# A third unnormalised panel in the differential layer, and norm gain and shift moved between VectorE and ScalarE

**Trace summary.** The page is one execution under the profiler, slowest core; times in us unless marked ns, Lnnn a source line. Parts: engine busy times, 40 slices in busy tenths (PEclk is TensorE's granted clock), DMA queues, the critical chain, the costliest instruction groups (busy, mean ns, idle before and its releaser), DMA issues.

```text
span 3522.6 us, 54260 instructions
## 1 busy us (share of the span) xinstructions
PE 3319.7 (94%) x20704; PEld 3051.4 (87%) x20704; DVE 1955.6 (56%) x2902; ACT 1170.8 (33%) x1850; POOL 64.8 (2%) x48
## 2 busy tenths in 40 slices
PE   7899999999989998999999888999999987999999
PEld 4776688999987775999999766899999887999999
DVE  4233356666365665685853545676663787633333
ACT  3244433111144554421112434331111586411111
POOL 1211000000000000000000000000000000000000
PEclk9999999999999998999999999999999998999999
DMA  5211125343221110253522200143432221222222
GB/s 193 57 46 37 39 81 182 126 161 126 76 69 43 43 42 17 60 202 104 186 85 66 68 18 18 54 154 127 163 123 69 75 60 44 64 78 72 77 72 77
DMA packets 443966, 304.23 MB, mean 86 GB/s; under 512 B 12483, under 2 KB 422726, under 8 KB 442822
## 3 DMA queue, kind: packets, MB, share of 16 engines
q1 hardware_dynamic: 433508, 293.75, 26.8%
q10 hardware_dynamic: 10338, 8.88, 0.8%
HBM read 298.49 MB, written 4.10 MB: 86 GB/s over the span
## 4 chain that ended last, share of the span: by engine, by line
PE 84%; ACT 6%; DVE 5%; issue 2%; DVEq 1%; ACTq 1%; DMA 1%; SPq 0%
PE psB L317 30%; PE psA L317 29%; PE psD L317 7%; PE psC L380 3%; PE psA L361 3%; PE psC L333 2%; PE psB L361 2%; PE psC L372 2%; ACT work L1553 1%; PE psD L859 1%; ACTq L1555 1%; ACT h_hi L1556 1%; PE psA L915 1%; DVE work L2587 1%; ACT work L419 1%
## 5 line engine op out<-in xcount | busy, mean ns | idle before, releaser
L1595 ACT ACTIVATE w_hi<-raw 128x1024 fp32r<-128x1024 f32 (+1 forms) x315 | 326.4, 1037 | 1118.6 <-PE psB L317 749.5
L2188 DVE TENSOR_TENSOR w_lo<-raw,w_hi 128x1024 fp32r<-128x1024 f32 (+1 forms) x315 | 375.7, 1194 | 292.8 <-ACT w_hi L1595 292.1
L317 PE MATMUL psA<-act_hi,w_hi 128*128 128x320 f32 x1600 | 373.6, 315 | 24.2 <-DVE w_lo L2188 14.9
L317 PE MATMUL psB<-act_hi,w_hi 128*128 128x320 f32 x1600 | 370.0, 312 | 9.9 <-DVE w_lo L2188 9.9
L317 PE MATMUL psA<-act_hi,w_lo 128*128 128x320 f32 x1600 | 373.1, 315 | 0.0
L317 PE MATMUL psB<-act_hi,w_lo 128*128 128x320 f32 x1600 | 371.9, 315 | 0.0
L317 PE MATMUL psA<-act_lo,w_hi 128*128 128x320 f32 x1600 | 369.2, 312 | 0.0
L317 PE MATMUL psB<-act_lo,w_hi 128*128 128x320 f32 x1600 | 368.1, 312 | 0.0
L2218 DVE SCALAR_TENSOR_TENSOR work<-work,silu_c 128x1024 f32<-128x1024 f32 x252 | 312.6, 1282 | 12.0 <-issue 0.5
L317 PEld LDWEIGHTS psA<-act_hi,w_hi 128*128 128x128 f32 x1600 | 274.0, 192 | 30.2 <-issue 20.0
L317 PEld LDWEIGHTS psB<-act_hi,w_hi 128*128 128x128 f32 x1600 | 275.5, 192 | 10.7 <-issue 10.7
(11 more groups left out here) (366 smaller groups left out, 5483.5 us busy)
## 6 DMA issues: line engine op xcount, KB each, us to landing
raw<-in_w_ffn_in SPq DMA_DIRECT2D x176, 512.0 KB, 3.8
work<-in_w_mod SPq DMA_DIRECT2D x144, 512.0 KB, 6.2
raw<-in_w_ffn_out SPq DMA_DIRECT2D x64, 512.0 KB, 4.0
raw<-in_w_ffn_out SPq DMA_DIRECT2D x32, 384.0 KB, 3.4
raw<-in_diff_w_in SPq DMA_DIRECT2D x24, 512.0 KB, 3.8
work<-in_w_mod SPq DMA_DIRECT2D x8, 1024.0 KB, 7.3
raw<-in_w_mod SPq DMA_DIRECT2D x16, 512.0 KB, 4.0
tables<-in_w_mod SPq DMA_DIRECT2D x16, 512.0 KB, 4.6
```

Of the source, the lines that this page charges most:

```text
L317: last = nc.tensor.matmul(out[:, b, 0:half], w[slot][:, kt * cols + c0:kt * cols + c0 + P], r[:, o:o + half], start=(kt == 0 and p == 0), ...
L1595: nc.scalar.activation(w_hi[s][:, 0:n], raw[s][:, 0:n], ACT.Copy).then_inc(hi_done, 1)
L2188: nc.vector.tensor_tensor(w_lo[s_][:, 0:n], raw[s_][:, 0:n], w_hi[s_][:, 0:n].bitcast(F32), ALU.subtract).then_inc(split_done, 1)
```

**Timings so far.**

| what | value |
|---|---|
| median of 3 runs | 3522.38 us (3516.85 to 3526.53) |
| profiled execution, its own time | 3524.33 us |
| span of its profile | 3522.6 us |
| PE busy | 3319.7 us (94%) |
| DVE busy | 1955.6 us (56%) |
| ACT busy | 1170.8 us (33%) |
| chain that ended last | PE 84%, ACT 6%, DVE 5% |
| mean granted PE clock | 0.972 |

**Computes.**

```python
def rmsnorm(x, g):
    xf = x.astype(jnp.float32)
    y = xf * lax.rsqrt(jnp.mean(xf * xf, axis=-1, keepdims=True) + EPS)
    return (y * g.astype(jnp.float32)).astype(x.dtype)
...
def diff_mixer(h, w_in, g_qk, lam, g_sub, w_o, lambda_init, ctx):
    b, s, _ = h.shape
    q, k, v = jnp.split(h @ w_in, 3, axis=-1)
    q = rmsnorm(q.reshape(b, s, DIFF_HEADS, 2, DIFF_HD), g_qk[0])
    k = rmsnorm(k.reshape(b, s, DIFF_HEADS, 2, DIFF_HD), g_qk[1])
    v = v.reshape(b, s, DIFF_HEADS, 2 * DIFF_HD)
    ...
    q = apply_rope(q, cos, sin)
    keys = jnp.concatenate([ctx[0], apply_rope(k, cos, sin)], axis=1)
...
        h = rmsnorm(x, g_norm1[l]) * (1.0 + mod[:, 1]) + mod[:, 0]
        out, ctx_tensors = token_mixer(l, h, ctx)
        x = x + mod[:, 2] * out
        h = rmsnorm(x, g_norm2[l]) * (1.0 + mod[:, 4]) + mod[:, 3]
        x = x + mod[:, 5] * swiglu(h, w_ffn_in[l], w_ffn_out[l])
```

**Modification.**

- In every norm DVE now multiplies `x` by the gain and by `rms` in one scalar_tensor_tensor, in two pieces (128 and 512 tokens). ACT adds the shift and rounds to the high part in one activation for each piece, without the drain and the separate rounding copy. DVE makes the low part as (scaled row + shift) - high part, again in two pieces.
- In norm 0 the eight multiplications by `rms`, which stood ahead of the first modulation, are now in the norm's own loop, since they need the gain.
- In layer 1 `first_panels` computes three panels: query, key and also value of head 0, the last into psB. Steps of head 0's chain are called between tiles of these panels on PE (`then`) and between tiles of the norm on ACT and DVE (the steps of `norm`). PE starts the query panel of head 1 before head 0's scores (4 tiles of it), and `head(h0, ..., first=True)` no longer does these 4.
- Waits on `rescaled` are numbered through `rescales`, as layer 1 now rescales three panels.

Left out of the diff below are the same renumbering in layers 2 and 3.

```diff
--- before.py
+++ after.py
@@ -44,6 +44,7 @@
 MRING = 6
 MUNITS = 6 * KT
 TILE_UNITS = 3
+FIRST_PANELS = [0, 2, 3, 2, 2, 2, 2, 2]
 LAMBDA_INIT = 0.8 - 0.6 * math.exp(-0.3)


@@ -581,6 +582,10 @@

             return (h_hi, h_lo) if n % 2 else (act_hi, act_lo)

+        def rescales(n):
+
+            return sum(FIRST_PANELS[m] for m in range(1, n))
+
         def shift_product(k, cond):

             return small[:, 48 + 2 * k + cond:49 + 2 * k + cond]
@@ -901,12 +906,15 @@
             LRU_PE.open(pe)
             pe.sem_inc(late_pairs_turned, 1)

-            def first_panels(n, tiles):
+            def first_panels(n, tiles, then={}):

                 hi, lo = gained_rows(n)
                 for k, (out, slot, split) in enumerate(tiles):
                     pe.wait_ge(split_done, split)
-                    pe.wait_ge(x_done, x_tiles[0] - 1 + k)
+                    if k < 2:
+                        pe.wait_ge(x_done, x_tiles[0] - 1 + k)
+                    elif k < 4:
+                        pe.wait_ge(rescaled, rescales(n) + k - 1)
                     for kt in range(KT):
                         pe.wait_ge(xg_done, (n - 1) * KT + kt + 1)
                         for p, (w, r) in enumerate(((w_hi, hi), (w_hi, lo), (w_lo, hi))):
@@ -915,10 +923,14 @@
                                 last = nc.tensor.matmul(out[:, b, 0:cols], w[slot][:, kt * P:(kt + 1) * P],
                                                         r[:, o:o + cols], start=(kt == 0 and p == 0),
                                                         stop=(kt == KT - 1 and p == 2))
+                        if (k, kt) in then:
+                            then[k, kt]()
                         if k == 0 and kt == 3:
                             pe.wait_ge(square_done, (n + 1) * KT)
                             sum_rows(psC, ones, [square_sum], TH).then_inc(sums_done, 1)
                     last.then_inc(gemm_done, 1)
+                    if k in then:
+                        then[k]()

             def late_wide():

@@ -1166,13 +1178,13 @@
                     def project_head(h, j, part):
                         if part[0] == 0:
                             pe.wait_ge(split_done, phases["diff"].of_head(h, j, 3))
-                        last = products(pe, psB if h is h0 else psD, (2, 0, 1)[j], KT, P, 0, h_hi, h_lo, 0, T, TH, part,
-                                        fresh=2 if h is h0 else None)
+                        last = products(pe, psD, (2, 0, 1)[j], KT, P, 0, h_hi, h_lo, 0, T, TH, part,
+                                        fresh=2 if h is h1 and j == 0 else None)
                         if part[-1] == KT - 1:
                             last.then_inc(gemm_done, 1)

                     def gq(h, k0, k1):
-                        if k0 == 0 and h is not h0:
+                        if k0 == 0 and h is not h1:
                             acts.wait(pe, "evv", h.last())
                         project_head(h, 0, range(k0, k1))

@@ -1182,7 +1194,7 @@
                         project_head(h, 1, range(k0, k1))

                     def gv(h, k0, k1):
-                        if k0 == 0 and h is not h0:
+                        if k0 == 0:
                             acts.wait(pe, "evk", h)
                         project_head(h, 2, range(k0, k1))

@@ -1228,11 +1240,13 @@

                     def head(h, more, first=False):

-                        n = h.next()
+                        n = h1 if first else h.next()
                         prep = (lambda step, *k: step(n, *k)) if more else (lambda step, *k: None)
-                        prep(gq, 0, 1)
+                        if not first:
+                            prep(gq, 0, 1)
                         turned_v(h)
-                        prep(gq, 1, 4)
+                        if not first:
+                            prep(gq, 1, 4)
                         acts.wait(pe, "v", h)
                         pe_turned(pe, A, h, 0, d_probs)
                         scores(h, 2)
@@ -1273,18 +1287,14 @@
                         pe_output(pe, A, pv, h, dV[h.k % 2], d_PT, d_PTp)
                         prep(scores, 1)

-                    h0 = Head(0, 0)
-                    first_panels(2, [(psD, 2, phases["diff"].first + 1), (psA, 0, phases["diff"].first + 2)])
-                    ssq(h0)
-                    gv(h0, 0, 2)
-                    acts.wait(pe, "rsq", h0)
-                    rotq(h0)
-                    gv(h0, 2, 4)
-                    ssk(h0)
-                    gv(h0, 4, 6)
+                    h0, h1 = Head(0, 0), Head(0, 1)
+                    first = phases["diff"].first
+                    first_panels(2, [(psD, 2, first + 1), (psA, 0, first + 2), (psB, 1, first + 3)],
+                                 {(1, 5): lambda: ssq(h0), (2, 1): lambda: rotq(h0), (2, 5): lambda: ssk(h0)})
+                    gq(h1, 0, 2)
                     acts.wait(pe, "rsk", h0)
                     rotk(h0)
-                    gv(h0, 6, 8)
+                    gq(h1, 2, 4)
                     kturn(h0)
                     acts.wait(pe, "kcache", h0)
                     acts.wait(pe, "evv", h0)
...
@@ -1549,12 +1559,9 @@
                 for kt in range(KT):
                     act.wait_ge(scaled_done, n * KT + kt + 1)
                     for cond, (t0, t1) in enumerate(((0, NCTX), (NCTX, T))):
-                        s_ = source[:, kt * T + t0:kt * T + t1]
-                        nc.scalar.activation(s_, s_, ACT.Identity, bias=mod_col(layer, 3 * which, kt, cond),
-                                             scale=gains[:, cond * KT + kt:cond * KT + kt + 1])
-                    act.drain()
-                    nc.scalar.activation(hi[:, kt * T:(kt + 1) * T], source[:, kt * T:(kt + 1) * T],
-                                         ACT.Copy).then_inc(h_hi_done, 1)
+                        o = slice(kt * T + t0, kt * T + t1)
+                        last = nc.scalar.activation(hi[:, o], source[:, o], ACT.Identity, bias=mod_col(layer, 3 * which, kt, cond))
+                    last.then_inc(h_hi_done, 1)
                     if kt in steps:
                         steps[kt]()
                 act.wait_ge(h_done, (n + 1) * KT)
@@ -1571,7 +1578,7 @@

             def taken(n, k, out, sq=None, func=ACT.Identity):

-                act.wait_ge(rescaled, 2 * (n - 1) + k + 1)
+                act.wait_ge(rescaled, rescales(n) + k + 1)
                 for f, o in ((ACT.Square, sq), (func, out)):
                     if o is not None:
                         for cond, (t0, t1) in enumerate(((0, NCTX), (NCTX, T))):
@@ -1772,10 +1779,10 @@
                         pes.wait(act, "ssk", h)
                         acts.mark(rstd(act, dsq_k, psC, 64, TH), "rsk")

-                    def evv(h, ps=psD):
+                    def evv(h):
                         act.wait_ge(gemm_done, phases["diff"].of_head(h, 2, 3))
                         dves.wait(act, "k", h)
-                        acts.mark(nc.scalar.activation(halves(dvt, TH), ps[:, :, 0:TH], ACT.Copy), "evv")
+                        acts.mark(nc.scalar.activation(halves(dvt, TH), psD[:, :, 0:TH], ACT.Copy), "evv")

                     def kout(h):
                         act.wait_ge(outs_done, h.at(32, 32))
@@ -1857,16 +1864,15 @@
                     def first_query():
                         acts.mark(taken(2, 0, dq_t[0], dsq_q), "evq")

-                    norm(2, {2: first_query})
-                    cached(h0)
-                    rsq(h0)
-                    acts.mark(taken(2, 1, dk_t[0][:, 0:T], dsq_k), "evk")
-                    rsk(h0)
-                    high(Head(0, 1), 0)
+                    def first_key():
+                        acts.mark(taken(2, 1, dk_t[0][:, 0:T], dsq_k), "evk")
+
+                    norm(2, {0: first_query, 1: lambda: high(Head(0, 1), 0), 2: lambda: rsq(h0), 3: lambda: cached(h0),
+                             4: first_key, 6: lambda: rsk(h0)})
                     kout(h0)
                     high(Head(0, 1), 1)
                     kcache(h0)
-                    evv(h0, psB)
+                    acts.mark(taken(2, 2, dvt), "evv")
                     exp(h0, 0)
                     head(h0, True, True)
                     head(Head(0, 1), True)
...
@@ -2128,10 +2134,6 @@
                 add_squares(x[:, kt * T:(kt + 1) * T], square0, square_sum0)
                 dve.drain()

-            dve.wait_ge(rstd_done, 1)
-            for kt in range(KT):
-                nc.vector.tensor_tensor(first_scaled[:, kt * T:(kt + 1) * T], x[:, kt * T:(kt + 1) * T], first_rms,
-                                        ALU.mult).then_inc(scaled_done, 1)
             pes.wait(dve, "lam")
             dves.mark(nc.vector.tensor_copy(neg_lambda, psC[:, 1, 0:1]), "lamall")
             dve.wait_ge(first_mod_turned, 1)
@@ -2275,20 +2277,25 @@
                 source = scaled if n else first_scaled
                 hi, lo = plain_rows(n)
                 lead = 2
```

(40 more changed lines are left out.)

**After the run.** The kernel needs nearly the same time, 0.30% less.

The changed kernel took 3509.80 us (median of 6 runs, 3507.97 to 3515.15), the kernel before 3522.09 us (median of 6 runs on the same chips). The ratio is 0.9970, with a 95% interval of 0.9960 to 0.9981: 12.3 us faster, by more than the noise, but well under half of the 28.5 us forecast. It lies above the range of 3485 to 3508.

The account below looks back on a forecast made before the run. The prediction took PE's waits in the norms for the chain through ACT and DVE as the bound, with DVE replacing ACT as pacer. Norms 17.5 + norm 0 1 + layer 1 10 = 28.5 us, giving 3494 us, between 3485 and 3508.

Parts of the forecast that it names:

- norm 0 gives perhaps 1 us: In norm 0, the first norm: the change was to save perhaps 1 us; no reason was stated.
- Norms 3 to 7: These five norms stand on the path; with DVE pacing instead of ACT each saves 3.5 us, 17.5 us together.
- 16.8 forecast: Norm length with DVE pacing: 8 x 1.84 = 14.7 us, plus one rescale (0.9) and one weight remainder (1.2).
- Norm 1: In norm 1: no gain, because PE waits for modulation weights there until 558 us.
- 5 x 3.5: Norms 3, 4, 5, 6 and 7: each 3.5 us less than 20.3 us, 17.5 us in all.
- Layer 1, start of the scores: Layer 1: value panel fills PE's hole, head 0's chain runs beside the norm; scores start near 1061, 8 us earlier.
- DVE's terms in the forecast: Layer 1, from 1033.0: norm 14.7, rescales 2.7, weight remainder 1.2, norms 1.8, rotations 4.2, stalls behind ACT 2 us.
- Layer 1, the four query tiles done ahead: Layer 1: four tiles of head 1's query panel (3.6 us) done early; 2 us counted, since they filled waits in head 0.

**Why the prediction was wrong.**

Main cause. The forecast of 28.5 us missed because one step of it, "norm 0 gives perhaps 1 us", had the wrong sign and a tenth of the size: put back alone, norm 0's old form made the kernel 11.2 us faster than the changed one. The eight multiplications by `rms`, which had been done before the first modulation, now run behind it, and the buffer that holds `rms` is the target of a weight load, which waits for their semaphore `scaled_done`. The load was issued at 74.7 us instead of 51.9. PE works in program order and had that load's product ahead of its first projection panel, so it stood idle for 12.4 us, and the first panel ended 11.0 us later. With only the `rms` moved to another buffer and the load's wait removed, everything else as changed, the kernel took 3495.96 us, 26.8 us under the kernel before (interval 20 to 32 us). With the same late load put alone into the kernel before, that one became 9.6 us slower (5 to 14). The prediction gave no reason for its 1 us and named no one who waits for `scaled_done`. That the 26.8 us come so near to the forecast 28.5 is in part luck, since its other terms missed by some microseconds too. Without the late load the 1 us may well have been right: the kernel with the buffer moved was 3.2 us faster than the one with norm 0's old form, but four runs of each overlap (3490.59 to 3500.03 us and 3497.36 to 3500.29).

The wait of 25.1 us stands at the load queue, and a load listed behind it in the same queue went out only at 75.1 us, after the first was released, where it had gone out at 65.9 in the kernel before. The page DMA: Bandwidth & Descriptors of the Trainium skill, section Anatomy of one DMA — SWDGE (gpsimd) path, says that any semaphore wait of a DMA happens on the issuing sequencer before dispatch. The trace agrees.

Norms 3 to 7, forecast 17.5 us. The mechanism was right. DVE took over from ACT on the chain that ended last, at 1.85 us a tile, and norm 3 took 16.85 us from first multiplication to last low part (16.8 forecast) instead of 20.3. With the old form put back in norms 1 and 3 to 7 the kernel was 18.3 us slower than the changed one (about 13 to 23). Norm 1, forecast to give nothing, gave 0.3 us (37.48 us from its first panel to the one behind it, then 37.14). In the two traces the gain at the five norms was 3.5, 3.0, 3.5, 2.1 and 3.5 us, 15.6 in all. "5 x 3.5" was too round: the new form takes 16.8 us in each, but norm 4 had taken 19.8 and norm 6 18.9.

Only 0.4 us of the 3.5 come from the pace, eight tiles at 1.85 instead of 1.90 us. The rest comes from steps of ACT that no longer stand on the chain. The old form held the rounding of a weight tile on ACT and the bias of a rescaled panel, together 3.3 us in norm 3, 2.8 in norm 4 and 1.9 in norm 6, which is the whole difference between them. It also held 1.8 us, beyond the pace of eight tiles, in which the first and the last tile pass from engine to engine. The new form holds 1.9 us of DVE's own rescale and weight remainder instead. In norm 3 of the kernel before, two roundings lie 4.23 us apart where the bias step (L1578) stands between them, 2.3 us more than elsewhere; 1.28 us of that is an activation table load. From the chain that ended last:

```profile
1486.37 0.74 ACT act_hi L1556
1487.13 1.28 ACT L1578
1488.42 0.40 ACT work L1578
...
1490.60 0.74 ACT act_hi L1556
```

A row in two pieces costs more than in one, and this is why DVE's pace barely beats ACT's. In the changed kernel one scalar_tensor_tensor of 640 columns (L459, of another step) was followed by the next instruction after 0.79 us, the pair of 128 and 512 after 0.93 us:

```profile
1053.14 0.88 DVE L459 SCALAR_TENSOR_TENSOR work<-work,vecs 128x640 f32<-128x640 f32 x1
1053.93 1.01 DVE L2288 SCALAR_TENSOR_TENSOR work<-x,gains,work 128x128 f32<-128x128 f32 x2
1054.86 1.01 DVE L2295 SCALAR_TENSOR_TENSOR h_lo<-work,mods,h_hi 128x128 fp32r<-128x128 f32 x2
```

The page VectorE: DVE Perf Modes of the Trainium skill, section The TRN2 errata — SBUF-src ops pay a fixed extra latency per instruction, says that operations on SBUF pay a fixed cost per instruction; the 0.14 us agree with it in kind.

Layer 1, start of the scores, forecast 8 us earlier. Measured 8.0 us, from 42.3 to 34.3 us behind the layer's first matmul. With the old order put back and the new norm kept it was 39.1 us: 3.2 us by the shorter norm, 4.8 us by the order. The mechanism held, but the size leans on the clock: the same layer 1 took 35.9 us to its first score in two other kernels, whose granted clock up to there was 0.95 instead of 1.00. DVE's terms in the forecast add up to 26.6 us from the norm's start, which is 1059.6 and not the 1061 that was written; measured were 27.8 us.

Layer 1, the four query tiles done ahead, forecast 2 us. Nothing came in the first head. From the first score to the output product of the first head it was 44.25 us before and 44.46 after. The mean granted clock in the 30 us behind the first score was 0.89 before and 0.77 after. These windows of the kernel before and then of the changed kernel (PE, PEld, DVE, ACT and POOL busy, granted clock, DMA share, GB/s) show it:

```profile
1068.87:1098.87 30.00, 27.92 (x153) 23.56 (x154) 17.25 (x35) 14.28 (x31) 0.00 (x0) 0.89 0.22 62
1098.87:1113.12 14.25, 13.10 (x77) 9.99 (x75) 8.75 (x17) 6.40 (x15) 0.00 (x0) 1.00 0.26 74
```

```profile
1068.19:1098.19 30.00, 26.43 (x129) 21.07 (x130) 16.29 (x34) 14.21 (x30) 0.00 (x0) 0.77 0.15 45
1098.19:1112.65 14.46, 13.31 (x78) 10.04 (x76) 8.75 (x17) 6.56 (x15) 0.00 (x0) 1.00 0.25 73
```

PE ran 129 matmuls instead of 153 in the same 30 us at a lower clock, so 24 matmuls fewer bought no time. The lower clock belongs to the new order: in the same 30 us it was 0.77 in the three other kernels with that order and 0.89 in the two others with the old one. Whether it was this clock or the softmax chain between the scores that ate the 2 us is not shown. The times don't settle what the new order of layer 1 brings to the end: with it put back the kernel's ratio was 0.9967 (0.9954 to 0.9979), with it 0.9970 (0.9960 to 0.9981).

Some of the rest hangs on PE's clock. The first panel was 11.0 us late, yet the kernel was only 7.8 us behind at norm 1; from 140 to 200 us of the kernel before, and for the same work in the changed one, the granted clock was 0.91 and 0.97. This is no refund for being late: with the late load put into the kernel before, the first panel was 12.3 us late and norm 1 12.6. In layer 2 the reverse happened. From the first panel of norm 4 to that of norm 5 the changed kernel took 321.2 us, the kernel before 321.3, although norm 4 saved 3.0. Of the three other kernels with the same code there, the one with the buffer moved took 321.3 us, and those with norm 0's old form and with layer 1's old order took 318.0. Equal stretches of the attention of layer 2, first in the changed kernel, then in the one with layer 1's order put back (columns as above):

```profile
2062.00:2112.00 50.00, 45.27 (x213) 32.98 (x213) 26.48 (x59) 21.48 (x49) 0.00 (x0) 0.93 0.07 21
2112.00:2162.00 50.00, 45.14 (x221) 33.74 (x221) 26.55 (x60) 22.76 (x51) 0.00 (x0) 0.97 0.07 21
```

```profile
2068.00:2118.00 50.00, 45.27 (x225) 34.03 (x224) 27.32 (x60) 22.40 (x51) 0.00 (x0) 0.97 0.07 21
2118.00:2168.00 50.00, 45.14 (x234) 34.73 (x233) 27.80 (x61) 23.64 (x54) 0.00 (x0) 1.00 0.07 21
```

PE is busy for the same 45.27 and 45.14 us, but with 12 and 13 matmuls fewer in it, at a granted clock of 0.93 and 0.97 instead of 0.97 and 1.00. The kernel with the buffer moved shows 0.93 and 0.97 too, the one with norm 0's old form 0.97 and 1.00. So 3 us of the sum go with the clock, not with the work. Each kernel left one trace, so it stays open whether this differs from execution to execution or belongs to the kernel.

**What to carry to other kernels.**

When work is moved behind a new dependency, list everyone who waits for its semaphore, the load queue above all: here the eight multiplications were cheap in either place, and what they held was the buffer of a load that PE wanted first. A temporary that lives longer after a change should get a buffer that no early load fills; moving it and dropping the load's wait was worth 14.5 us, more than the 12.3 us that the change had brought. And a wait is worth what stands behind it in the engine's own order: PE's product of that load was not needed for the first panel, it only stood ahead of it.

**What the runs showed of the hardware that I had not expected.**

The granted clock of PE differs between traces in stretches where the code is the same. From norm 4 to norm 5, with the new norm form, PE took 318.0 us in two traces and 321.2 and 321.3 in two others. The kernel with the old form in norms 1 and 3 to 7 had a stretch of 10 us at 0.72 in layer 1's heads, where the changed kernel ran at 1.00. Differences of 3 to 5 us in one trace are therefore no proof of an effect. The share of layer 1's order could be seen at the first score, as 4.8 us against one pair of traces and 3.2 us against two others, but not in the times.
